# Merging the low-rank lifts and the second block's rotations into one stage without barriers

## The diff under test

Lifts and rotations become one stage. TensorE interleaves them, with PSUM banks 0 to 3 for lifts and 4 to 7 for rotations; ScalarE alone drains the lifts; the 14 rotations are put in another order, and for the four of the latent queries VectorE also does the cosine product, so that GpSimd has 10 instead of 14. ScalarE makes the high parts of the first head, and VectorE its low parts, inside the stage, ahead of the last two rotations. The barriers between lifts, rotations and heads are replaced by waits on single results, and GpSimd's fill of the ones beside the values moves ahead of the rotations.

```diff
             if kind == "mla":
                 if hd == 3 and part == 0:
                     act.wait_ge(*turned.at("heads", l, 0, len(head_tiles(l)) - 1))
+                act.wait_ge(*act_moved.at(("lift", l), lift_kinds(l)[1 - part][hd][-1]))
+                if part == 1:
+                    act.wait_ge(*roped.at(("rope2", l), "sum", OF_QUERIES[hd]))
                 d, src = ((k[0][0:96, :], mla_k[0:96, hd, :]), (q[0][0:96, 0:w], mla_q[0:96, hd, 0:w]))[part]
                 nc.scalar.activation(d, src, ACT.Copy).then_inc(*act_moved.on("high", l, n, ("keys", "queries")[part]))
                 return
...
         def heads_act(act, l):
             tiles_ = head_tiles(l)
             for part in range(2):
-                prepare_act(act, l, 0, part)
-            for part in range(2):
                 prepare_act(act, l, 1, part)
             shift_act(act, l, 0)
             for n in range(HEADS):
...
 
         def heads_dve(dve, l):
             units = len(head_units(l))
-            for j, k in enumerate((operand(1), operand(3), operand(5), mla_round(1, 3))):
-                nc.vector.memset(k[96:97, :].bitcast(F32), 1.0).then_inc(*fused.on("ones", l, j))
-            for name, low, raw, high in (("keys", mla_round(1, 0)[0:96, :], mla_k[0:96, 0, :], operand(1)[0:96, :]),
-                                         ("queries", mla_round(0, 0)[0:96, 0:head_queries(l)],
-                                          mla_q[0:96, 0, 0:head_queries(l)], operand(0)[0:96, 0:head_queries(l)])):
-                dve.wait_ge(*act_moved.at("high", l, 0, name))
-                nc.vector.tensor_tensor(low, raw, high.bitcast(F32), ALU.subtract).then_inc(*fused.on("low", l, name))
+            dve.wait_ge(*act_moved.at(("lift", l), lift_kinds(l)[2][-1]))
+            for j, k in enumerate((operand(3), operand(5), mla_round(1, 3))):
+                nc.vector.memset(k[96:97, :].bitcast(F32), 1.0).then_inc(*fused.on("ones", l, j + 1))
             for n in range(-1, HEADS + 1):
                 if n + 1 < HEADS:
                     for u in range(units):
...
         def heads_pool(pool, l):
             pool.wait_ge(*roped.at(("rope2", l), "sum", len(rope2) - 1))
             pool.wait_ge(*act_moved.at("k_pe", l, MLA_H - 1))
-            nc.gpsimd.memset(val_parts[:, :, :, 1, :], 1.0).then_inc(ones_set, 1)
-            before = ones_set, l + 1
+            before = cosines, len(rope1) + (l + 1) * (len(rope2) - len(OF_QUERIES))
             for part in range(2):
                 before = prepare_pool(pool, l, 1, part, before)
             for n in range(HEADS + 1):
...
                                                                          for j in range(2))
 
         rope2 = [(k_pe[:, 0:SEQ], 64, 32, "rot32", trig[:, 2, :], trig[:, 3, :])]
-        rope2 += [full("large", gqa_q[:, t, 0:SEQ]) for t in range(4)] + [full("large", gqa_k[:, 0:SEQ])]
         rope2 += [full("small", b[:, t, 0:SEQ]) for b in (diff_q, diff_k) for t in range(2)]
         rope2 += [(b, 64, 32, "rot32", trig[:, 2, :], trig[:, 3, :])
                   for b in [mla_q[:, t, 0:SEQ] for t in range(4)]]
+        rope2 += [full("large", gqa_q[:, t, 0:SEQ]) for t in range(4)] + [full("large", gqa_k[:, 0:SEQ])]
+        OF_QUERIES = range(5, 9)
 
         def rope_pe(pe, tag, jobs):
             for j, (a, p0, n, m, c, s) in enumerate(jobs):
...
                 pe.matmul(ps[p0:p0 + n, j % 8, :], cc(m)[p0:p0 + n, p0:p0 + n], a[p0:p0 + n], start=True, stop=True)\
                     .then_inc(*multiplied.on(tag, j))
 
-        def rope_pool(pool, tag, jobs, done):
+        def rope_pool(pool, tag, jobs, done, skipped=()):
             for j, (a, p0, n, m, c, s) in enumerate(jobs):
+                if j in skipped:
+                    continue
                 a = a[p0:p0 + n]
                 pool.wait_ge(*multiplied.at(tag, j))
-                if done + j:
-                    pool.wait_ge(cosines, done + j)
+                if done:
+                    pool.wait_ge(cosines, done)
                 nc.gpsimd.tensor_tensor(a, a, c[p0:p0 + n], ALU.mult).then_inc(cosines, 1)
+                done += 1
 
         def rope_dve(dve, tag, jobs, done):
             for j, (a, p0, n, m, c, s) in enumerate(jobs):
...
                 for c0, cn in own:
                     jobs.append((96, cn, [(qb[:, k, hd * 96:hd * 96 + 96], q_low[:, k, c0:c0 + cn]) for k in range(2)],
                                  mla_q[0:96, hd, c0:c0 + cn]))
+            for hd in range(MLA_H):
                 for c0, cn in BOTH:
                     jobs.append((64, cn, [(kvb[:, hd * P:hd * P + 64], kv_low[:, c0:c0 + cn])], mla_k[0:64, hd, c0:c0 + cn]))
             v = kvb.rearrange("p (h n) -> p h n", h=MLA_H)[:, :, 64:128]
...
                 jobs.append((P, 256, [(kv_low[:, t * P:(t + 1) * P], v)], val_parts[:, t, 0:2, 0:3:2, :]))
             return jobs
 
-        def lift_pe(pe, l):
+        def lift_kinds(l):
+
+
+            n = 2 if with_context(l) else 1
+            queries = [range(n * hd, n * hd + n) for hd in range(MLA_H)]
+            keys = [range(n * MLA_H + 2 * hd, n * MLA_H + 2 * hd + 2) for hd in range(MLA_H)]
+            return queries, keys, range((n + 2) * MLA_H, (n + 2) * MLA_H + 6)
+
+        def lift_rope_pe(pe, l):
+            tag, jobs = ("rope2", l), lifts(l)
+            queries, keys, values = lift_kinds(l)
+
+            def lift(g):
+                n, cn, products, _ = jobs[g]
+                if g >= 4:
+                    pe.wait_ge(*act_moved.at(("lift", l), g - 4))
+                for k, (lhs, rhs) in enumerate(products):
+                    mm = pe.matmul(ps[0:n, g % 4, 0:cn], lhs, rhs, start=(k == 0), stop=(k == len(products) - 1))
+                mm.then_inc(*multiplied.on("lift", l, g))
+
+            def rotate(j):
+                a, p0, n, m, _, _ = rope2[j]
+                if j in OF_QUERIES:
+                    pe.wait_ge(*act_moved.at(("lift", l), queries[j - OF_QUERIES[0]][0]))
+                if j >= 4:
+                    pe.wait_ge(*roped.at(tag, "sine", j - 4))
+                pe.matmul(ps[p0:p0 + n, 4 + j % 4, :], cc(m)[p0:p0 + n, p0:p0 + n], a[p0:p0 + n], start=True, stop=True)\
+                    .then_inc(*multiplied.on(tag, j))
+
+            rotate(0)
+            for hd in range(MLA_H):
+                for g in queries[hd]:
+                    lift(g)
+                rotate(1 + hd)
+            for j in OF_QUERIES:
+                rotate(j)
+            for hd in range(MLA_H):
+                for g in keys[hd]:
+                    lift(g)
+                rotate(9 + hd)
+            rotate(13)
+            for g in values:
+                lift(g)
+            for g in values[-4:]:
+                pe.wait_ge(*act_moved.at(("lift", l), g))
+            for j in range(10, 14):
+                pe.wait_ge(*roped.at(tag, "sine", j))
+
+        def lift_act(act, l):
             jobs = lifts(l)
-            for g, (n, cn, products, _) in enumerate(jobs):
-                if g >= 8:
-                    pe.wait_ge(*moved_at(("lift", l), g - 8))
-                for k, (lhs, rhs) in enumerate(products):
-                    mm = pe.matmul(ps[0:n, g % 8, 0:cn], lhs, rhs, start=(k == 0), stop=(k == len(products) - 1))
-                mm.then_inc(*multiplied.on("lift", l, g))
-
-        def lift_move(e, which, l):
-            jobs = lifts(l)
-            for g, (n, cn, _, d) in enumerate(jobs):
-                if g % 2 != which:
-                    continue
-                e.wait_ge(*multiplied.at("lift", l, g))
-                also = ("lift done", l) if g >= len(jobs) - 2 else None
-                s = in_pairs(ps[0:n, g % 8, 0:cn], d)
-                if which == 0:
-                    nc.scalar.activation(d, s, ACT.Copy).then_inc(*act_moved.on(("lift", l), g, also=also))
+            queries, keys, values = lift_kinds(l)
+
+            def move(g):
+                n, cn, _, d = jobs[g]
+                act.wait_ge(*multiplied.at("lift", l, g))
+                nc.scalar.activation(d, in_pairs(ps[0:n, g % 4, 0:cn], d), ACT.Copy).then_inc(*act_moved.on(("lift", l), g))
+
+            for hd in range(MLA_H):
+                for g in queries[hd]:
+                    move(g)
+            act.wait_ge(*roped.at(("rope2", l), "sum", 0))
+            for hd in range(MLA_H):
+                nc.scalar.activation(mla_k[64:96, hd, :], k_pe[64:96, :], ACT.Copy).then_inc(*act_moved.on("k_pe", l, hd))
+            for hd in range(MLA_H):
+                for g in keys[hd]:
+                    move(g)
+                if hd == 1:
+                    for part in range(2):
+                        prepare_act(act, l, 0, part)
+            for g in values:
+                move(g)
+
+        def lift_rope_dve(dve, l, done):
+            tag = ("rope2", l)
+
+            def sine(j):
+                a, p0, n, _, c, s = rope2[j]
+                dve.wait_ge(*multiplied.at(tag, j))
+                if j >= 4:
```

(57 more changed lines are left out.)

## The program it belongs to

```python
q = (_rms(q_a, g_mla_q) @ w_mla_qb).reshape(B, T, MLA_HEADS, MLA_NOPE + MLA_ROPE)       # 4 heads of 64 + 32
q_nope, q_pe = q[..., :MLA_NOPE], _rope_2(q[..., MLA_NOPE:], rope_small)
k_pe = _rope_2(kv_a[..., MLA_KV_RANK:][:, :, None, :], rope_small)                      # one key part for all heads
kv = (_rms(c_kv, g_mla_kv) @ w_mla_kvb).reshape(B, T, MLA_HEADS, MLA_NOPE + MLA_V)
k_nope, v_mla = kv[..., :MLA_NOPE], kv[..., MLA_NOPE:]
q_d, k_d = _rope_2(dq, rope_small), _rope_2(dk, rope_small)       # heads of 32
q_g, k_g = _rope_2(_rms(gq, g_gqa_q), rope_large), _rope_2(_rms(gk, g_gqa_k), rope_large)   # heads of 64
# _rope_2: [x1*cos - x2*sin, x2*cos + x1*sin]; context tokens are not rotated
# then softmax(q k^T * scale) v per head
```

## The kernel as it stood

| | |
|---|---|
| time, median of 3 runs | 3684.94 us (3684.64 to 3688.76) |
| profiled execution, its own time | 3680.0 us |
| its span | 3678.2 us |
| PE busy | 3375.2 us (92%) |
| DVE busy | 1362.9 us (37%) |
| ACT busy | 880.6 us (24%) |
| POOL busy | 684.0 us (19%) |
| from 1726 to 1763 us (rotations of layer 0): PE, DVE, POOL busy | 14.11, 25.25, 30.15 us of 37; granted TensorE clock 0.66 |
| from 2932 to 2975 us (rotations of layer 1): PE, DVE, POOL busy | 20.14, 27.65, 29.61 us of 43; granted TensorE clock 0.68 |

### One profiled run, no edit

The page is one execution under the profiler, slowest core; times in us unless marked ns, Lnnn a source line. Parts: engine busy times, 40 slices in busy tenths (PEclk is TensorE's granted clock), DMA queues, the critical chain, the costliest instruction groups (busy, mean ns, idle before and its releaser), DMA issues. The chain is left out here.

```text
span 3678.2 us, 33515 instructions
## 1 busy us (share of the span) xinstructions
PE 3375.2 (92%) x12414; PEld 2109.8 (57%) x12414; DVE 1362.9 (37%) x1973; ACT 880.6 (24%) x1538; POOL 684.0 (19%) x414
## 2 busy tenths in 40 slices
PE   7899999999899999898799789999989979789997
PEld 3344454544444444455565568888864646458886
DVE  2236258283100000306467561111141556741113
ACT  1010030101100001202356442222221235532222
POOL 0100020000000000102324222222210032334442
PEclk9999999998899999899899899999999989899999
DMA  4114305251788889310011101111112001112221
GB/s 155 57 46 189 142 24 217 103 217 48 263 322 321 320 321 324 115 46 23 19 32 46 35 35 60 66 69 57 68 35 76 35 16 34 37 58 100 94 91 57
DMA packets 68407, 402.15 MB, mean 109 GB/s; under 512 B 8736, under 2 KB 10144, under 8 KB 26320
## 3 DMA queue, kind: packets, MB, share of 16 engines
q1 hardware_dynamic: 58752, 364.16, 28.2%
q0 software_dynamic: 9552, 36.64, 2.6%
HBM read 369.04 MB, written 16.25 MB: 105 GB/s over the span
## 5 line engine op out<-in xcount | busy, mean ns | idle before, releaser
L1554 PE MATMUL ps<-arena_round 128*128 128x512 f32 (+1 forms) x1584 | 541.1, 354 | 0.0
L1879 POOL TENSOR_TENSOR arena_round<-ring,arena_round 128x1024 fp32r<-128x1024 f32 x148 | 357.4, 2415 | 741.5 <-ACT arena_round L1693 741.5
L646 PE MATMUL ps<-h,ring 128*128 128x512 f32 (+1 forms) x1152 | 427.5, 533 | 4.3 <-DVE mods L805 3.2
L1553 PE MATMUL ps<-h_round,arena_round 128*128 128x512 f32 (+1 forms) x1056 | 378.7, 359 | 13.1 <-DVE arena_round L580 12.9
L2025 PE MATMUL ps<-ring,arena 128*128 128x512 f32 x736 | 331.5, 599 | 12.6 <-DMA ring<-in_stream 9.9
L646 PEld LDWEIGHTS ps<-h,ring 128*128 128x128 f32 x1152 | 218.6, 190 | 213.4 <-issue 205.2
L1555 PE MATMUL ps<-h_round,arena_round 128*128 128x512 f32 (+1 forms) x1056 | 335.3, 359 | 0.0
L1554 PEld LDWEIGHTS ps<-arena_round 128*128 128x128 f32 x1584 | 298.3, 188 | 44.5
L1553 PE MATMUL ps<-arena_round 128*128 128x512 f32 x720 | 258.2, 359 | 21.8 <-DVE h L519 18.3
L1194 PE MATMUL ps<-work,arena 128*128 128x512 f32 (+1 forms) x560 | 269.4, 568 | 5.3 <-ACT work L1249 5.1
L1180 PE MATMUL ps<-arena_round 128*128 128x512 f32 (+2 forms) x504 | 243.0, 555 | 6.3 <-ACT arena_round L1222 6.3
(11 more groups left out here) (290 smaller groups left out, 4174.4 us busy)
## 6 DMA issues: line engine op xcount, KB each, us to landing
ring<-in_stream SPq DMA_DIRECT2D x324, 1024.0 KB, 4.9
y_rows<-arena POOLq DMA_DIRECT2D x23, 512.0 KB, 8.3
arena<-arena SPq DMA_DIRECT2D x72, 96.0 KB, 2.2
arena<-arena SPq DMA_DIRECT2D x24, 192.0 KB, 3.0
x<-in_xT SPq DMA_DIRECT2D x4, 512.0 KB, 6.1
h_rows<-arena POOLq DMA_DIRECT2D x4, 512.0 KB, 3.6
arena<-in_trig POOLq DMA_DIRECT2D x2, 1024.0 KB, 5.6
arena<-arena SPq DMA_DIRECT2D x16, 128.0 KB, 2.4
```

The source lines that it names most:

```text
L646: mm = pe.matmul(ps[:, banks[pi], 0:cn], w, rhs(k, c0, cn), start=(k == 0), stop=(k == K - 1))
L1553: pe.matmul(ps[:, banks[pi], 0:cn], wh, high[:, c0:c0 + cn], start=start, stop=False)
L1554: pe.matmul(ps[:, banks[pi], 0:cn], wh, low[:, c0:c0 + cn], start=False, stop=False)
L1879: nc.gpsimd.tensor_tensor(w_low[:, s, :], ring[:, c % RING, a:a + HALF * P], w_high[:, s, :].bitcast(F32), ALU.subtract).then_inc(low_spli ...
```

## Expected

GpSimd's 14 cosine products were taken to bound the kernel before the first scores; laying rotations under lifts saves 21.5 us per layer, memset delay and faster scores about cancelling: 3684.9 - 43 = 3642 us, range 3632 to 3653.

## Measured

The kernel now needs 0.9% less time.

The changed kernel takes 3652.41 us (median of 4 runs, 3651.39 to 3658.25) against 3686.66 us for the kernel before (4 runs): ratio 0.991, 95% interval 0.9898 to 0.9922. It is 34 us faster, 9 us less than the 43 us forecast, at the upper end of the range.

What follows compares the result with a forecast made beforehand.

Steps and rivals of the forecast that it cites:

- the 43 us forecast: Between first lift and first score: the change saves 21.5 us in layer 0 and 21.5 us in layer 1, all on the path.
- The sum: Merged stage: VectorE's last sine a little behind TensorE's own work; scores some 36 us (layer 0), 30 us (layer 1) after first lift.
- the 34 us forecast: Merged stage, layer 0: TensorE's own work, lifts and rotations together, takes about 34 us.
- The step that failed: First head: moved memsets delay the first maximum about 1 us per layer; TensorE without 22 us idle gives about that back.
- the forecast's 1 us: First head: the three memsets moved behind the stage delay the first maximum by about 1 us per layer.

## Afterwards

### Why the prediction was right in direction and 9 us too large

**What made the gain: the overlap.** The kernel went from 3686.7 to 3652.4 us. Before, TensorE stood idle for 22.89 us in layer 0 and 22.25 us in layer 1 before the first head's scores, behind 26.2 us of cosine products on GpSimd, memsets and low parts. Laid under the lifts, the rotations let the first score come 35.8 us (layer 0) and 32.1 us (layer 1) after the stage's start instead of 57.6 and 51.6 us. With TensorE doing all lifts first and only then the rotations, and ScalarE in the same order, the first scores came after 49.1 and 44.8 us and the kernel took 3675.65 us: 23 of the 34 us are the overlap, with what the clock adds to it (its mean over the stages fell from 1.00 to 0.78). The rest came with the barriers that went, the operands made inside and the other parts of the change, which weren't taken apart.

**Right, in part by luck: layer 0's stage.** The sum said 36 us from the stage's start to the first score; it measured 35.8 us. As forecast, TensorE's products bound first and then VectorE, up to the last sine. But two errors cancel: TensorE's own products took 31.9 us instead of the 34 us forecast, at a clock of 1.00 from end to end, and it then waited 3.9 us for the last sine instead of 2 us. In an unaltered repeat the same stage began at half clock and took 39.0 us.

**Off by 2 us: layer 1's stage.** The sum said 30 us, with the last sine about 1 us behind the 29 us of TensorE's own products; it measured 32.1 us. TensorE's products took 28.4 us, and the wait for the last sine 3.65 us. (These products are fewer than in layer 0, 44 lift products instead of 60; the forecast spoke only of a hotter start.) For VectorE the sum took 0.68 us for each of its 32 rotation operations. That holds for the sines, which read one operand from PSUM, but not for adds and cosines, which read two from SBUF. Groups of the stage in layer 1 of the changed kernel (busy us, mean ns):

```profile
L1354 POOL TENSOR_TENSOR arena<-arena 128x512 f32<-128x512 f32 x9 | 12.2, 1352 | 13.9 <-PE ps L1538 13.8
...
L1606 DVE TENSOR_TENSOR arena<-arena,work 128x512 f32<-128x512 f32 x9 | 8.2, 925 | 0.0
...
L1592 DVE TENSOR_TENSOR work<-ps,arena 128x512 f32<-128x512 f32 x9 | 6.2, 687 | 4.2 <-PE ps L1538 4.1
...
L1596 DVE TENSOR_TENSOR arena<-arena 32x512 f32<-32x512 f32 x4 | 4.2, 1057 | 0.0
```

The add (L1606) takes 925 ns, where it took 691 ns in the rotation stage before, and the cosine (L1596) 1057 ns, where the sine (L1592) takes 687 ns. GpSimd's product (L1354) went the other way, from 1777 to 1352 ns. From 2912.7 us on VectorE ran all but without a wait to the last sine; the three adds and two cosines of that time that ran beside GpSimd's products took about 3 us more than the same number of sines (an estimate from the timeline). The low parts went the other way and made up for some of it: 1.6 us instead of 3.1 us in the kernel before. With the four cosines put back on GpSimd the stage got no shorter, 32.6 us. The Trainium skill, "SBUF — State Buffer", section "Who interferes with whom", states that a VectorE instruction with two SBUF inputs contends with a GpSimd one that reads SBUF, while one with at most one SBUF input, outside its two-port modes, doesn't; the rows agree.

**Right, with a reason too many: GpSimd.** The forecast said that GpSimd no longer bounds because it keeps 10 of its 14 products and starts them early. With the four put back on GpSimd VectorE still never waited for it, the first scores came after 35.7 and 32.6 us, and the kernel took 3651.14 us, the same time. So the number of products didn't matter; the early start was enough.

**Wrong: the first head.** The step that failed said that the memsets moved behind the stage cost about 1 us per layer, and that TensorE, with no 22 us of idle time ahead of the scores, gives as much back. A little did come back: the first 12 score products took 3.3 us instead of 4.18 us. But then the first head ran slower, not faster: from the first score to the first value product it took 18.9 and 17.8 us instead of 14.95 and 12.7 us, 9.1 us lost. That is about the gap between the measured 34 us and the 43 us forecast.

What lengthened it is the granted clock, and the memsets' gap has a part in it. TensorE still waits 3.9 us in front of the scores; at the end of that wait the clock was still 1.00, but it fell to 0.50 as the scores began and stayed there for 16 us or so, where in the kernel before it had fallen at the start of the long wait and was back about 6 us after the first score. Unaltered and run again, the kernel showed the slow first head again (18.8 and 17.3 us, mean clock 0.59 and 0.52), though there the clock fell before the first score. With the three memsets moved behind the first head's maxima and nothing else, the stretches were 15.7 and 11.9 us, in sum what they were before the change, at a clock of 0.73 and 0.86; the kernel took 3649.4 us. With unused products in TensorE's gaps before the scores and inside the first head as well, the clock was 1.00 and the stretches 12.8 and 11.6 us; the kernel took 3645.4 us, 9.8 us less than the unaltered one beside it. At like clock the memsets' own share measured 1.0 us in one layer and 2.7 us in the other, so the forecast's 1 us was at the low end; the half clock stood nowhere in its sum.

The Trainium skill, "TensorE: Matmul & The Clock Gate", section "What's actually happening", states that half speed is the default and that activity releases it. The runs agree in that filled gaps held the clock at 1.00 under the first head; they don't where the clock fell inside the merged stage while TensorE was busy throughout (the last section).

**What stays open.** Filling only the gap in front of the scores held the clock in layer 1 (12.9 us) up to its last few us, but not in layer 0 (18.4 us). Moving only the memsets shortened the half clock in both layers. So both the wait before and the waits within the first head seem to matter, the memsets' among them, but how much each does is open: there is one trace of each altered kernel, and the clock's course differs between the two executions of the unaltered one.

### What to carry to other kernels

When a wait of TensorE is cut, read the granted clock behind it as well as the idle time: a short wait followed by work with gaps can put the half clock under the very work that was moved forward, and here, products that nobody uses, placed in the gaps, together with three memsets moved out of the way, showed the cost and took it away. Before moving work off the engine that seems to bound, ask whether it is its amount or its late start that counts. Durations of VectorE operations with two SBUF operands should be taken from a stretch in which GpSimd is as busy beside them as it will be after the change.

### What was not expected of the hardware

- The granted clock also fell to half where TensorE had no gap that the trace shows. In the repeat of the changed kernel, inside the merged stage of layer 1 (columns: stretch, length, PE busy, granted clock, DMA):

```profile
2920.00:2922.00 2.00, 2.00 (x6) 1.00 0.04 8
2922.00:2924.00 2.00, 2.00 (x4) 0.60 0.00 0
2924.00:2926.00 2.00, 2.00 (x4) 0.54 0.00 0
2926.00:2928.00 2.00, 2.00 (x6) 1.00 0.00 0
```

  These are rotations and lifts of 64 output rows. In the first trace of the same kernel the stage ran at 1.00 from end to end. A dip of about the same length came in this stage in three more traces: with the four cosines back on GpSimd, with the gap before the scores filled, and with all gaps filled, each with a stretch of 2 us at 0.50 and TensorE busy throughout it.
- Sharing slowed either side, by turns: GpSimd's cosine product took 1777 ns beside adds of 691 ns before, and 1352 ns beside adds of 925 ns after.
